# Splitting a GeLU gate and an output combine into blocks inside the scan loops of a recurrent group

## The chip, the cores and the metric

The kernel runs on the eight cores of one Trainium2 chip. Each core computes one of the eight sequences of the batch, and the cores do not talk to each other. The time of a run is the device time of the slowest core in microseconds (us); the time of a kernel is the median over its runs.

The engines of a core that matter here are TensorE (PE, matmuls into PSUM), ScalarE (ACT, functions such as Exp and Ln), VectorE (DVE, products, sums, scans) and SyncE (SP, which starts transfers). Each runs its own instructions in program order and waits on semaphores for the others.

## The reference

One encoder layer on 4096 positions of 1024 channels: a norm, one projection, two groups of heads side by side (attention and a recurrent group), an output projection and a feed-forward part. The change lies in the recurrent group alone:

```python
def rglru_direction(xc, w_r, b_r, w_i, b_i, lam, reverse):
    r = jax.nn.sigmoid(block_diag_linear(xc, w_r, b_r))
    i = jax.nn.sigmoid(block_diag_linear(xc, w_i, b_i))
    log_a = -LRU_C * r * jax.nn.softplus(-lam)
    a = jnp.exp(log_a)
    u = jnp.sqrt(-jnp.expm1(2.0 * log_a)) * (i * xc)
    # h[t] = a[t] * h[t-1] + u[t]   (or from the end, if reverse)
...
    xc = centred_depthwise_conv(xf, conv_w, conv_b)
    h_fwd = rglru_direction(xc, ..., reverse=False)
    h_bwd = rglru_direction(xc, ..., reverse=True)
    y = jax.nn.gelu(gr) * (h_fwd + h_bwd)
```

`xr` and `gr` are two slices, 512 channels each, of the projection. Only `y` leaves the group.

## The kernel before

The program is written out engine by engine in one stream. A helper, `S.op`, keeps for each tile who wrote and who read it last and puts a semaphore wait in front of an instruction where that is needed. So the order of the source is the order on each engine, and nothing reorders it.

The stages, each closed by a barrier over all engines, are: norm and transpose of `x`; the recurrent group; the projections of V, q and k; attention; output projection and feed-forward.

The recurrent group makes four passes, `c` = 0 to 3, one for each 128 channels (the partitions), with all 4096 positions along the free dimension in eight blocks of `TB` = 512. One pass does this:

1. Projection (L386, L390): for each block, eight matmuls each for `xr` and `gr`. ScalarE copies the results from PSUM to `XRp` (fp32, L393) and `Gb` (bf16, L395).
2. Convolution (L398, L403): four VectorE operations over 4096 columns from `XRp` to `XC`; ScalarE then makes a bf16 copy `XCb` (L406).
3. GeLU of `Gb`, in the tanh form written as g times a sigmoid, which is made of Exp, Ln and Exp: three VectorE operations (L408 to L411), three ScalarE activations (L412 to L414) and one VectorE product (L415), each over 4096 columns. The space of `XRp`, no longer needed, holds the intermediate `T1`. The result goes back to `Gb`.
4. For each direction `d`, first a sigmoid loop over the blocks (two matmuls, L425 and L427; two sigmoids on ScalarE, L429 and L432; a VectorE product, L435), then an exponent loop over the blocks: A (L442), A2 (L445), Ln (L448) and Exp (L450) on ScalarE, then the product U (L451) and the scan (L455 forward, L461 backward) on VectorE. Tiles `tA`, `tA2` and `tU` are double. The forward scan writes `Hf`, the backward one writes `HBv`, which again is the space of `XRp`.
5. Combine: `Hf` + `HBv` (L465) and the product with `Gb` into `mixL` (L467), each over 4096 columns.

Sigmoid and the Exp/Ln pair need different function tables on ScalarE; a table load (ACT_TABLE_LOAD) stands in front of the first activation of each loop. The next pass can copy into `XRp` only when L465 has read it, and into `Gb` only when L467 has.

Of the kernel before, what the change touches and what calls it, by code (L numbers as in the profile page):

```python
# [28 lines left out]
GELU_C1 = 2.0 * math.sqrt(2.0 / math.pi)  # L29
GELU_C2 = GELU_C1 * 0.044715  # L30
# [115 lines left out]
def build_nc(stage=99, dbg=None):  # L146
# [33 lines left out]
    with es:  # L180
        S = Sched(nc, es)
        pe, act, dve, pool, sp = S.pe, S.act, S.dve, S.pool, S.sp

        def sbuf(st, name, shape, dt, side="right"):
            return st.enter_context(nc.sbuf_tensor("sb_" + name, list(shape), dt, side=side))
# [11 lines left out]
        ones_b = lsbuf(es, "ones_b", [P, P], BF16)  # L197
# [103 lines left out]
        with st1:  # L301
# [55 lines left out]
            with st1b:  # L357
# [8 lines left out]
                tA2 = [sbuf(st1b, "tA2_%d" % i, [P, TB], F32) for i in range(2)]  # L366
                tU = [sbuf(st1b, "tU_%d" % i, [P, TB], F32) for i in range(2)]
                Rb = sbuf(st1b, "Rb", [P, T], BF16)
                IXb = sbuf(st1b, "IXb", [P, T], BF16)
                R_Rb = [Res() for _ in range(NB)]; R_IX = [Res() for _ in range(NB)]  # L370
                pz = [psum(st1b, "pz%d" % i, [P, TB], F32) for i in range(4)]
# [7 lines left out]
                for c in range(4):  # L379
# [22 lines left out]
                    for tap in range(1, 4):  # L402
# [1 line left out]
                            out=XC[:], in0=XRp[:, tap:tap + T], scalar=prm[:, cw0 + tap:cw0 + tap + 1], in1=XC[:],  # L404
                            op0=ALU.mult, op1=ALU.add), reads=[R_XR, R_XC, R_prm], writes=[R_XC])
                    S.op(act, lambda e: e.copy(out=XCb[:], in_=XC[:]), reads=[R_XC], writes=[R_XCb])  # L406
                    T1 = XRp[:, 2:T + 2]
                    S.op(dve, lambda e: e.tensor_tensor(out=T1, in0=Gb[:], in1=Gb[:], op=ALU.mult), reads=[R_Gb, R_XC], writes=[R_XR])  # L408
                    S.op(dve, lambda e: e.tensor_scalar(out=T1, in0=T1, scalar1=GELU_C2, scalar2=GELU_C1, op0=ALU.mult, op1=ALU.add),
                         reads=[R_XR], writes=[R_XR])  # L410
                    S.op(dve, lambda e: e.tensor_tensor(out=T1, in0=T1, in1=Gb[:], op=ALU.mult), reads=[R_XR, R_Gb], writes=[R_XR])  # L411
                    S.op(act, lambda e: e.activation(out=T1, in_=T1, func=AF.Exp, scale=-1.0), reads=[R_XR], writes=[R_XR])  # L412
                    S.op(act, lambda e: e.activation(out=T1, in_=T1, func=AF.Ln, bias=1.0), reads=[R_XR], writes=[R_XR])
                    S.op(act, lambda e: e.activation(out=T1, in_=T1, func=AF.Exp, scale=-1.0), reads=[R_XR], writes=[R_XR])  # L414
                    S.op(dve, lambda e: e.tensor_tensor(out=Gb[:], in0=Gb[:], in1=T1, op=ALU.mult), reads=[R_XR, R_Gb], writes=[R_Gb])  # L415
                    HBv = XRp
                    for d in range(2):
                        m_r = d * 8 + c
                        m_i = d * 8 + 4 + c
                        col = d * 4 + c  # L420
                        order = list(range(NB)) if d == 0 else list(range(NB - 1, -1, -1))
                        for bi, b in enumerate(order):
                            blk = slice(b * TB, (b + 1) * TB)
                            pr, pi_ = bi % 2, 2 + bi % 2
                            S.op(pe, lambda e, pr=pr, blk=blk: e.matmul(pz[pr][:], lhsT=wbd[:, m_r, :], rhs=XCb[:, blk], start=True, stop=True),  # L425
                                 reads=[R_wbd, R_XCb], writes=[R_pz[pr]])
                            S.op(pe, lambda e, pi_=pi_, blk=blk: e.matmul(pz[pi_][:], lhsT=wbd[:, m_i, :], rhs=XCb[:, blk], start=True, stop=True),  # L427
                                 reads=[R_wbd, R_XCb], writes=[R_pz[pi_]])
                            S.op(act, lambda e, pr=pr, blk=blk: e.activation(out=Rb[:, blk], in_=pz[pr][:], func=AF.Sigmoid,  # L429
                                                                             bias=prm[:, PC_BR + col:PC_BR + col + 1]),  # L430
                                 reads=[R_pz[pr], R_prm], writes=[R_Rb[b]])
                            S.op(act, lambda e, pi_=pi_, blk=blk: e.activation(out=IXb[:, blk], in_=pz[pi_][:], func=AF.Sigmoid,  # L432
                                                                               bias=prm[:, PC_BI + col:PC_BI + col + 1]),
                                 reads=[R_pz[pi_], R_prm], writes=[R_IX[b]])
                            S.op(dve, lambda e, blk=blk: e.tensor_tensor(out=IXb[:, blk], in0=IXb[:, blk], in1=XC[:, blk], op=ALU.mult),  # L435
                                 reads=[R_IX[b], R_XC], writes=[R_IX[b]])
                        for bi, b in enumerate(order):
                            blk = slice(b * TB, (b + 1) * TB)
                            k2 = bi % 2
                            A, A2, U = tA[k2], tA2[k2], tU[k2]  # L440
# [12 lines left out]
                            if d == 0:
                                init = 0.0 if b == 0 else Hf[:, b * TB - 1:b * TB]
                                S.op(dve, lambda e, blk=blk, init=init, A=A, U=U: e.tensor_tensor_scan(  # L455
                                    out=Hf[:, blk], data0=A[:], data1=U[:], initial=init, op0=ALU.mult, op1=ALU.add),
                                     reads=[rA, rU, R_Hf], writes=[R_Hf])
                            else:
                                lo, hi = 2 + b * TB, 2 + (b + 1) * TB
                                init = 0.0 if bi == 0 else HBv[:, hi:hi + 1]  # L460
                                S.op(dve, lambda e, lo=lo, hi=hi, init=init, A=A, U=U: e.tensor_tensor_scan(  # L461
                                    out=HBv[:, hi - 1:lo - 1:-1], data0=A[:, ::-1], data1=U[:, ::-1], initial=init,
                                    op0=ALU.mult, op1=ALU.add),
                                     reads=[rA, rU, R_XR], writes=[R_XR])
                    S.op(dve, lambda e: e.tensor_tensor(out=Hf[:], in0=Hf[:], in1=HBv[:, 2:T + 2], op=ALU.add),  # L465
                         reads=[R_Hf, R_XR], writes=[R_Hf])
                    S.op(dve, lambda e, c=c: e.tensor_tensor(out=mixL[:, c, :], in0=Hf[:], in1=Gb[:], op=ALU.mult),  # L467
                         reads=[R_Hf, R_Gb], writes=R_mix[4 + c])
                S.barrier()
            if stage <= 2:  # L470
                return nc
# [63 lines left out]
        with st2:  # L535
            NPT = 4
            NSL = 3
            PT = [sbuf(st2, "PT%d" % i, [P, 2, TB], BF16) for i in range(NPT)]
            accb = [sbuf(st2, "accb0", [P, 2, TB], BF16)] * 2
            acc32 = sbuf(st2, "acc32", [P, 2, TB], F32)  # L540
# [300 lines left out]
```

How the kernel before makes its waits and increments, by code:

```python
    def wait(self, tok):  # L57
        sem, val = tok[0], tok[1]
        k = tok[3]
        if self.seen.get(k, 0) >= val:
            return
        self.e.wait_ge(sem, val)
        self.seen[k] = val
# [47 lines left out]
    def op(self, eng, fn, reads=(), writes=(), inc=True):  # L111
        self._deps(eng, reads, writes)
        ins = fn(eng.e)
        if inc:
            eng.cnt += 1
            ins.then_inc(eng.sem, 1)
            tok = (eng.sem, eng.cnt, eng, eng.name)
        else:
            tok = (eng.sem, eng.cnt + 1, eng, eng.name)
        self._record(tok, reads, writes)
        return ins
# [1 line left out]
    def dma(self, q, out, in_, dsem, reads=(), writes=()):  # L123
        self._deps(q, reads, writes)
        ins = q.e.dma_start(out=out, in_=in_)
        dsem.cnt += 16
        ins.then_inc(dsem.sem, 16)
        tok = (dsem.sem, dsem.cnt, None, id(dsem))
        self._record(tok, reads, writes)
        return ins
```

## Time and profile before

| | us |
|---|---|
| median of 3 runs | 3770.82 |
| lowest and highest run | 3768.06, 3870.85 |
| the profiled execution | 3772.37 |
| its span, slowest core | 3770.9 |
| span of the fastest core | 3750.0 |
| VectorE busy over the span | 1849.9 (49%) |
| ScalarE busy over the span | 1856.3 (49%) |
| TensorE busy over the span (matmuls) | 2633.3 (70%) |

A row of the order of time gives start, duration, engine, line, operation, tiles, shapes and count; in brackets stands how long the engine was idle before it and what released it. Durations of single instructions on one engine can overlap a little where the second waits for nothing.

### The profile page before, as it was taken

What the parts mean: (1) busy time and instruction counts of PE and PEld (TensorE: products, weight loads), DVE (VectorE), ACT (ScalarE), POOL (GpSimd) and SP (SyncE); (2) the same over time, 40 slices, a digit from 0 to 9 for tenths busy, and PEclk for the clock granted to TensorE, in tenths of its full rate; (3) what the DMA queues carried; (4) which work ended last, traced back from release to release, by engine and by line L of the source; (5) the groups of instructions that cost most, each with busy time, mean ns of one, the idle gap of its engine ahead of it and who ended that gap; (6) DMA issues with size and microseconds to landing.
All of it is one profiled execution on the core that took longest, in us unless ns stands there. A gap on an engine that the chain in (4) does not pass through costs nothing.

```text
span 3770.9 us, 37545 instructions; the slowest of 8 cores (3750.0 to 3770.9 us)
## 1 busy us (share of the span) xinstructions
PE 2633.3 (70%) x11003; PEld 969.2 (26%) x11206; DVE 1849.9 (49%) x2110; ACT 1856.3 (49%) x2340; POOL 14.6 (0%) x34
## 2 busy tenths in 40 slices
PE   0334333398777777777777777757898988988989
PEld 0211101163111111111111111113343443433434
DVE  1455565511766676667667776652213222222222
ACT  1364764611777777777877777751111111111121
POOL 0000000000000000000000000000000000000000
PEclk9966666599888888888888888878999999989989
DMA  6575000000000000000000000015233342343332
GB/s 125 145 113 82 0 6 0 6 17 26 13 1 1 1 1 1 1 1 1 1 1 1 1 1 1 1 58 155 90 101 112 102 122 78 101 123 101 101 101 90
DMA packets 222639, 186.62 MB, mean 49 GB/s; under 512 B 22100, under 2 KB 204500, under 8 KB 221432
## 3 DMA queue, kind: packets, MB, share of 16 engines
q1 hardware_dynamic: 220856, 159.03, 14.1%
q0 software_dynamic: 1584, 25.17, 4.8%
q8 instruction: 96, 1.57, 0.2%
q14 instruction: 103, 0.84, 0.1%
HBM read 192.55 MB, written 41.44 MB: 62 GB/s over the span
## 4 chain that ended last, share of the span: by engine, by line
PE 54%; DVE 16%; ACT 15%; issue 10%; DMA 5%; DVEq 0%; ACTq 0%; SPq 0%; POOL 0%; POOLq 0%
PE ps_ps_o L582 11%; PE ps_pg L734 8%; PE ps_pu L738 8%; PE ps_po L749 8%; PE ps_ps_s L561 5%; DVE ps_ps_s L567 3%; PE ps_pq L514 3%; PE ps_po L700 3%; ACT sb_PT L570 2%; DVE sb_accb L592 2%; PE ps_ps_s L606 2%; DMA sb_hblk<-x 2%; PE ps_pq L490 2%; DVE sb_acc L598 2%; ACT sb_PT L574 2%
## 5 line engine op out<-in xcount | busy, mean ns | idle before, releaser
L582 PE MATMUL ps_ps_o<-sb_PT,sb_Vt 128*128 128x512 bf16 x1965 | 678.9, 427 | 349.4 <-ACT sb_PT L570 143.3
L574 ACT ACTIVATE sb_PT<-ps_ps_s,sb_strip 128x1024 bf16<-128x1024 f32 x840 | 869.5, 1152 | 43.7 <-PE ps_ps_s L561 30.1
L561 PE MATMUL ps_ps_s<-sb_qT,sb_kT 64*128 64x512 bf16 x2048 | 437.6, 424 | 85.3 <-ACT sb_rz L608 39.4
L592 DVE TENSOR_TENSOR sb_accb<-sb_accb,sb_PT 128x1024 bf16<-128x1024 bf16 x512 | 353.2, 690 | 71.4 <-ACT sb_PT L574 51.5
L742 DVE TENSOR_TENSOR sb_actT<-ps_pu,sb_sg 128x512 bf16<-128x512 f32 x176 | 121.8, 692 | 507.8 <-PE ps_pu L738 487.7
L741 ACT ACTIVATE sb_sg<-ps_pg 128x512 f32<-128x512 f32 x176 | 105.1, 597 | 474.5 <-PE ps_pg L734 474.4
L749 PE MATMUL ps_po<-sb_wd,sb_actT 128*128 128x512 bf16 x1384 | 303.9, 379 | 1.3
L570 ACT ACTIVATE sb_PT<-ps_ps_s 128x1024 bf16<-128x1024 f32 x184 | 188.3, 1023 | 211.1 <-DVE ps_ps_s L567 182.4
L582 PEld LDWEIGHTS ps_ps_o<-sb_PT,sb_Vt 128*128 128x128 bf16 x2048 | 128.5, 99 | 625.9 <-issue 625.9
L598 DVE TENSOR_TENSOR sb_acc<-sb_acc,sb_accb 128x1024 f32<-128x1024 f32 x224 | 274.5, 1225 | 24.0 <-DVE sb_accb L592 0.9
L561 PEld LDWEIGHTS ps_ps_s<-sb_qT,sb_kT 64*128 64x128 bf16 x2048 | 101.3, 94 | 629.5 <-issue 629.5
L567 DVE TENSOR_TENSOR ps_ps_s<-ps_ps_s,sb_strip 128x1024 f32<-128x1024 f32 x184 | 222.9, 1226 | 34.8 <-PE ps_ps_s L561 34.8
L425 PE MATMUL ps_pz<-sb_XCb,sb_wbd 128*128 128x512 bf16 x61 | 34.8, 570 | 251.6 <-ACT sb_Rb L429 175.0
L589 DVE TENSOR_TENSOR sb_accb<-sb_PT 128x1024 bf16<-128x1024 bf16 x256 | 176.6, 690 | 41.4 <-ACT sb_PT L574 24.2
L734 PE MATMUL ps_pg<-sb_mixA,sb_wg 128*128 128x512 bf16 x688 | 183.9, 388 | 12.5 <-DVE sb_mixL L720 10.6
L734 PE MATMUL ps_pg<-sb_mixL,sb_wg 128*128 128x512 bf16 x688 | 184.5, 389 | 0.8
L738 PE MATMUL ps_pu<-sb_mixA,sb_wu 128*128 128x512 bf16 x688 | 182.1, 385 | 0.8
L749 PEld LDWEIGHTS ps_po<-sb_wd,sb_actT 128*128 128x128 bf16 x1408 | 137.7, 98 | 166.2
L738 PE MATMUL ps_pu<-sb_mixL,sb_wu 128*128 128x512 bf16 x688 | 179.2, 380 | 0.8
L754 ACT ACTIVATE sb_junk<-sb_hblk 128x1024 bf16<-128x1024 f32 x32 | 33.8, 1056 | 267.0 <-DVE sb_hblk L752 267.0
L610 DVE TENSOR_TENSOR sb_oo<-sb_oo,sb_rz 128x1024 f32<-128x1024 f32 x32 | 39.2, 1225 | 192.2 <-ACT sb_rz L609 192.2
L700 PE MATMUL ps_po<-sb_wout,sb_mixA 128*128 128x512 bf16 x256 | 76.3, 427 | 77.0 <-DVE sb_hblk L703 62.9
(116 smaller groups left out, 2653.2 us busy)
## 6 DMA issues: line engine op xcount, KB each, us to landing
sb_wg<-w_gate_b SPq DMA_DIRECT2D x88, 512.0 KB, 4.1
sb_wu<-w_up_b SPq DMA_DIRECT2D x88, 512.0 KB, 5.0
sb_xt<-x SPq DMA_DIRECT2D x32, 512.0 KB, 3.3
sb_hblk<-x SPq DMA_DIRECT2D x32, 512.0 KB, 6.4
out<-sb_ot SPq DMA_DIRECT2D x32, 512.0 KB, 2.7
w_gate_b<-w_gate POOLq DMA_DIRECT2D x4, 1408.0 KB, 15.7
w_up_b<-w_up POOLq DMA_DIRECT2D x4, 1408.0 KB, 13.3
w_down_b<-w_down POOLq DMA_DIRECT2D x11, 512.0 KB, 5.5
```

Source lines behind the costliest of these rows:

```text
L561: S.op(pe, lambda e, w=w, rows=rows: e.matmul(ps_s[sl][:, w, :], lhsT=kT[rows, h, ktl], rhs=qT[rows, h, qblk], start=True, stop=True), rea ...
L567: S.op(dve, lambda e: e.tensor_tensor(out=ps_s[sl][:], in0=ps_s[sl][:], in1=strip32[:, h, J:J - TB:-1].unsqueeze(1).to_broadcast([P, 2, TB ...
L570: S.op(act, lambda e: e.activation(out=PT[pl][:], in_=ps_s[sl][:], func=AF.Exp), reads=[R_sl[sl]], writes=[R_PT[pl]])
L574: S.op(act, lambda e: e.activation(out=PT[pl][:], in_=ps_s[sl][:], func=AF.Exp, bias=strip32[:, h, cc:cc + 1]), reads=[R_sl[sl], R_strip], ...
L582: S.op(pe, lambda e, w=w: e.matmul(ps_o[:, w, :], lhsT=Vt[:, kt, h * P:(h + 1) * P], rhs=PT[pl][:, w, :], start=(kt == 0), stop=(kt == NT ...
L589: S.op(dve, lambda e: e.tensor_tensor(out=accb[ab][:], in0=PT[pp][:], in1=PT[pl][:], op=ALU.add), reads=[R_PT[pp], R_PT[pl]], writes=[R_ac ...
L592: S.op(dve, lambda e: e.tensor_tensor(out=accb[ab][:], in0=accb[ab][:], in1=PT[pl][:], op=ALU.add), reads=[R_PT[pl], R_acc[ab]], writes=[R ...
L598: S.op(dve, lambda e: e.tensor_tensor(out=acc32[:], in0=acc32[:], in1=accb[ab][:], op=ALU.add), reads=[R_acc[ab], R_a32], writes=[R_a32])
L700: S.op(pe, lambda e, e_=e_, pp=pp, tok=tok, cols=cols: e.matmul(po[pp][:], lhsT=mixs[e_ // 4][:, e_ % 4, tok], rhs=wout[:, e_, cols], star ...
L734: S.op(pe, lambda e, j=j, pp=pp, ws=ws, fc=fc: e.matmul(pg[pp][:], lhsT=wg[ws][:, j, fc], rhs=mixs[j // 4][:, j % 4, blk], start=(j == 0), ...
L738: S.op(pe, lambda e, j=j, pp=pp, ws=ws, fc=fc: e.matmul(pu[pp][:], lhsT=wu[ws][:, j, fc], rhs=mixs[j // 4][:, j % 4, blk], start=(j == 0), ...
L749: S.op(pe, lambda e, f=f, pp=pp, s=s, cols=cols: e.matmul(po[pp][:], lhsT=actT[:, f, s * P:(s + 1) * P], rhs=wd[:, f, cols], start=(f == 0 ...
```

## The change

In step 3 the seven GeLU operations over 4096 columns become a function `gelu_block(b)` over 512 columns, with a resource `R_T1[b]` for each block's part of `XRp` and a new bf16 tile `GG` for the result, so that `Gb` keeps the plain gate. The function is called in the forward exponent loop, right after each block's scan. In step 5 the two operations over 4096 columns become two over 512 columns, right behind each block's backward scan; the product reads `GG`. Two variables, `DEPTH` and `FILLER`, are defined ahead of attention; `FILLER` is false, and `DEPTH` is set to the value that it had.

```diff
+                GG = sbuf(st1b, "GG", [P, T], BF16)
+                R_GG = [Res() for _ in range(NB)]; R_T1 = [Res() for _ in range(NB)]
...
-                    T1 = XRp[:, 2:T + 2]
-                    S.op(dve, lambda e: e.tensor_tensor(out=T1, in0=Gb[:], in1=Gb[:], op=ALU.mult), reads=[R_Gb, R_XC], writes=[R_XR])
...
-                    S.op(dve, lambda e: e.tensor_tensor(out=Gb[:], in0=Gb[:], in1=T1, op=ALU.mult), reads=[R_XR, R_Gb], writes=[R_Gb])
+                    def gelu_block(b):
+                        blk = slice(b * TB, (b + 1) * TB)
+                        T1 = XRp[:, 2 + b * TB:2 + (b + 1) * TB]
+                        rT = R_T1[b]
+                        S.op(dve, lambda e: e.tensor_tensor(out=T1, in0=Gb[:, blk], in1=Gb[:, blk], op=ALU.mult),
+                             reads=[R_Gb, R_XC, R_XR], writes=[rT])
+                        S.op(dve, lambda e: e.tensor_scalar(out=T1, in0=T1, scalar1=GELU_C2, scalar2=GELU_C1, op0=ALU.mult, op1=ALU.add),
+                             reads=[rT], writes=[rT])
+                        S.op(dve, lambda e: e.tensor_tensor(out=T1, in0=T1, in1=Gb[:, blk], op=ALU.mult), reads=[rT, R_Gb], writes=[rT])
+                        S.op(act, lambda e: e.activation(out=T1, in_=T1, func=AF.Exp, scale=-1.0), reads=[rT], writes=[rT])
+                        S.op(act, lambda e: e.activation(out=T1, in_=T1, func=AF.Ln, bias=1.0), reads=[rT], writes=[rT])
+                        S.op(act, lambda e: e.activation(out=T1, in_=T1, func=AF.Exp, scale=-1.0), reads=[rT], writes=[rT])
+                        S.op(dve, lambda e: e.tensor_tensor(out=GG[:, blk], in0=Gb[:, blk], in1=T1, op=ALU.mult),
+                             reads=[rT, R_Gb, R_XR], writes=[R_GG[b]])
...
                                      reads=[rA, rU, R_Hf], writes=[R_Hf])
+                                gelu_block(b)
                             else:
...
                                      reads=[rA, rU, R_XR], writes=[R_XR])
-                    S.op(dve, lambda e: e.tensor_tensor(out=Hf[:], in0=Hf[:], in1=HBv[:, 2:T + 2], op=ALU.add),
-                         reads=[R_Hf, R_XR], writes=[R_Hf])
-                    S.op(dve, lambda e, c=c: e.tensor_tensor(out=mixL[:, c, :], in0=Hf[:], in1=Gb[:], op=ALU.mult),
-                         reads=[R_Hf, R_Gb], writes=R_mix[4 + c])
+                                S.op(dve, lambda e, blk=blk, lo=lo, hi=hi: e.tensor_tensor(out=Hf[:, blk], in0=Hf[:, blk], in1=HBv[:, lo:hi], op=ALU.add),
+                                     reads=[R_Hf, R_XR], writes=[R_Hf])
+                                S.op(dve, lambda e, blk=blk, c=c: e.tensor_tensor(out=mixL[:, c, blk], in0=Hf[:, blk], in1=GG[:, blk], op=ALU.mult),
+                                     reads=[R_Hf, R_GG[b]], writes=[R_mix[4 + c][b]])
```

How the order on the engines moves, at two places. The first is ScalarE in the forward exponent loop, from the first block into the second. The kernel before (in brackets the semaphores that an instruction waits on: s_act is ScalarE's own, s_dve VectorE's):

```order
L442 ACTIVATE sb_tA_0<-sb_Rb,sb_cst 128x512 [waits s_act]
L445 ACTIVATE sb_tA2_0<-sb_Rb,sb_cst 128x512
L448 ACTIVATE sb_tA2_0<-sb_tA2_0 128x512 [waits s_act]
L450 ACTIVATE sb_tA2_0<-sb_tA2_0 128x512 [waits s_act]
L442 ACTIVATE sb_tA_1<-sb_Rb,sb_cst 128x512
```

The changed kernel at the same place, where the same four activations stand at L450 to L458:

```order
L450 ACTIVATE sb_tA_0<-sb_Rb,sb_cst 128x512 [waits s_act]
L453 ACTIVATE sb_tA2_0<-sb_Rb,sb_cst 128x512
L456 ACTIVATE sb_tA2_0<-sb_tA2_0 128x512 [waits s_act]
L458 ACTIVATE sb_tA2_0<-sb_tA2_0 128x512 [waits s_act]
L418 ACTIVATE sb_XRp<-sb_XRp 128x512 [waits s_dve]
L419 ACTIVATE sb_XRp<-sb_XRp 128x512 [waits s_act]
L420 ACTIVATE sb_XRp<-sb_XRp 128x512 [waits s_act]
L450 ACTIVATE sb_tA_1<-sb_Rb,sb_cst 128x512
```

GeLU's three activations of the first block now stand between the two blocks, the first of them with a wait on VectorE. On VectorE in the same loop of the changed kernel (U is L459, the scan L463, printed under the name of a related operation):

```order
L459 TENSOR_TENSOR sb_tU_0<-sb_tA2_0,sb_IXb 128x512 [waits s_act,s_dve]
L463 SCALAR_TENSOR_TENSOR sb_Hf<-sb_tA_0,sb_tU_0 128x512 [waits s_dve]
L413 TENSOR_TENSOR sb_XRp<-sb_Gb 128x512
L415 TENSOR_SCALAR sb_XRp<-sb_XRp 128x512 [waits s_dve]
L417 TENSOR_TENSOR sb_XRp<-sb_XRp,sb_Gb 128x512 [waits s_dve]
L421 TENSOR_TENSOR sb_GG<-sb_Gb,sb_XRp 128x512 [waits s_act]
L459 TENSOR_TENSOR sb_tU_1<-sb_tA2_1,sb_IXb 128x512 [waits s_act]
```

Before, U and the scan of each block stood alone there. GeLU's three VectorE operations come behind the scan of their block, and the product into `GG` behind GeLU's activations and ahead of the next U. The second place is VectorE at the end of the backward loop of a pass, before:

```order
L461 SCALAR_TENSOR_TENSOR sb_XRp<-sb_tA,sb_XRp,sb_tU 128x512 [waits s_dve]
L451 TENSOR_TENSOR sb_tU<-sb_tA_1,sb_IXb 128x512 [waits s_act]
L461 SCALAR_TENSOR_TENSOR sb_XRp<-sb_tA,sb_XRp,sb_tU 128x512 [waits s_dve]
L465 TENSOR_TENSOR sb_Hf<-sb_Hf,sb_XRp 128x4096 [waits s_dve]
L467 TENSOR_TENSOR sb_mixL<-sb_Hf,sb_Gb 128x4096 [waits s_dve]
```

And in the changed kernel, where the next pass's convolution (L400) follows:

```order
L459 TENSOR_TENSOR sb_tU<-sb_tA_1,sb_IXb 128x512 [waits s_act]
L470 SCALAR_TENSOR_TENSOR sb_XRp<-sb_tA,sb_XRp,sb_tU 128x512 [waits s_dve]
L474 TENSOR_TENSOR sb_Hf<-sb_Hf,sb_XRp 128x512 [waits s_dve]
L476 TENSOR_TENSOR sb_mixL<-sb_Hf,sb_GG 128x512 [waits s_dve]
L400 TENSOR_SCALAR sb_XC<-sb_XRp,sb_prm 128x4096 [waits s_act]
```

The sum and the product of 4096 columns are gone; each block has its own of 512 columns behind its scan.

## Rows read from the trace of the kernel before

**Rows 1.** The page: its first line.
```profile
span 3770.9 us, 37545 instructions; the slowest of 8 cores (3750.0 to 3770.9 us)
```

**Rows 2.** Busy time by stretch: pass 1 to the next, and the last pass.
```profile
core 6: us, PE busy (x) PEld busy (x) DVE busy (x) ACT busy (x) POOL busy (x), PEclk, DMA share, GB/s
343.60:479.60 136.00, 46.69 (x159) 16.13 (x161) 82.51 (x59) 87.32 (x120) 0.97 (x2) 0.65 0.06 12
617.40:734.60 117.20, 18.94 (x37) 3.55 (x34) 82.50 (x58) 78.82 (x105) 0.00 (x0) 0.52 0.00 0
```

**Rows 3.** Order of time, pass 1, GeLU: start, us, engine, line, operation [idle before].
```profile
359.92 3.60 ACT L406 CAST sb_XCb<-sb_XC 128x4096 bf16<-128x4096 f32 x1 [14.65 <-DVE sb_XC L403]
359.93 4.43 DVE L408 TENSOR_TENSOR sb_XRp<-sb_Gb 128x4096 f32<-128x4096 bf16 x1
...
363.67 0.59 PE L425 MATMUL ps_pz<-sb_XCb,sb_wbd 128*128 128x512 bf16 x1 [19.13 <-ACT sb_XCb L406]
...
364.47 2.30 DVE L409 TENSOR_SCALAR sb_XRp<-sb_XRp 128x4096 f32<-128x4096 f32 x1
...
366.87 4.43 DVE L411 TENSOR_TENSOR sb_XRp<-sb_XRp,sb_Gb 128x4096 f32<-128x4096 f32 x1
371.39 3.62 ACT L412 ACTIVATE sb_XRp<-sb_XRp 128x4096 f32<-128x4096 f32 x1 [7.87 <-DVE sb_XRp L411]
...
378.81 3.62 ACT L414 ACTIVATE sb_XRp<-sb_XRp 128x4096 f32<-128x4096 f32 x1
382.44 1.28 ACT L429 ACT_TABLE_LOAD   x1
...
383.74 0.69 ACT L429 ACTIVATE sb_Rb<-ps_pz,sb_prm 128x512 bf16<-128x512 f32 x1
```

**Rows 4.** Order of time, pass 1, forward exponent loop, second block.
```profile
397.08 0.70 ACT L442 ACTIVATE sb_tA<-sb_Rb,sb_cst 128x512 f32<-128x512 bf16 x1
...
398.49 0.63 ACT L448 ACTIVATE sb_tA<-sb_tA 128x512 f32<-128x512 f32 x1
399.21 0.63 ACT L450 ACTIVATE sb_tA<-sb_tA 128x512 f32<-128x512 f32 x1
399.75 0.71 ACT L442 ACTIVATE sb_tA<-sb_Rb,sb_cst 128x512 f32<-128x512 bf16 x1
399.94 0.69 DVE L451 TENSOR_TENSOR sb_tU<-sb_tA,sb_IXb 128x512 f32<-128x512 f32 x1 [0.57 <-ACT sb_tA L450]
...
400.74 1.28 DVE L455 TENSOR_TENSOR_SCAN sb_Hf<-sb_tA,sb_Hf,sb_tU 128x512 f32<-128x512 f32 x1
```

**Rows 5.** Order of time, pass 1, backward loop and the next pass's start.
```profile
430.77 0.69 DVE L451 TENSOR_TENSOR sb_tU<-sb_tA,sb_IXb 128x512 f32<-128x512 f32 x1 [3.47 <-ACT sb_tA L450]
...
450.15 1.28 DVE L461 TENSOR_TENSOR_SCAN sb_XRp<-sb_tA,sb_XRp,sb_tU 128x512 f32<-128x512 f32 x1
451.54 4.43 DVE L465 TENSOR_TENSOR sb_Hf<-sb_Hf,sb_XRp 128x4096 f32<-128x4096 f32 x1
456.06 0.59 ACT L393 COPY sb_XRp<-ps_pz 128x512 f32<-128x512 f32 x1 [6.80 <-DVE sb_Hf L465]
456.07 4.42 DVE L467 TENSOR_TENSOR sb_mixL<-sb_Hf,sb_Gb 128x4096 bf16<-128x4096 f32 x1
456.79 3.57 PE L386 MATMUL ps_pz<-sb_nT,sb_wxr 128*128 128x512 bf16 x8 [23.93 <-ACT sb_XRp L393]
460.59 0.58 ACT L395 CAST sb_Gb<-ps_pz 128x512 bf16<-128x512 f32 x1 [3.94 <-DVE sb_mixL L467]
...
461.32 1.89 PE L390 MATMUL ps_pz<-sb_nT,sb_wgr 128*128 128x512 bf16 x8 [0.96 <-ACT sb_Gb L395]
```

**Rows 6.** Order of time, feed-forward stage: a table load behind a wait.
```profile
2587.72 1.28 ACT L741 ACT_TABLE_LOAD   x1 [13.90 <-PE ps_pg L734]
```

**Rows 7.** Order of time, pass 1, sigmoid loop: four products without waits.
```profile
386.94 2.49 DVE L435 TENSOR_TENSOR sb_IXb<-sb_IXb,sb_XC 128x512 bf16<-128x512 bf16 x4
```

**Rows 8.** Groups by line and form, VectorE, up to 735 us (busy us, mean ns).
```profile
L329 DVE TENSOR_SCALAR sb_nb<-sb_xt,sb_stat 128x1024 bf16<-128x1024 f32 x32 | 23.8, 744 | 27.7 <-ACT sb_stat L326 27.7
```

More of the change, by code:

```diff
@@ L406, in build_nc @@
                     S.op(act, lambda e: e.copy(out=XCb[:], in_=XC[:]), reads=[R_XC], writes=[R_XCb])
-                    T1 = XRp[:, 2:T + 2]
-                    S.op(dve, lambda e: e.tensor_tensor(out=T1, in0=Gb[:], in1=Gb[:], op=ALU.mult), reads=[R_Gb, R_XC], writes=[R_XR])
-                    S.op(dve, lambda e: e.tensor_scalar(out=T1, in0=T1, scalar1=GELU_C2, scalar2=GELU_C1, op0=ALU.mult, op1=ALU.add),
-                         reads=[R_XR], writes=[R_XR])
-                    S.op(dve, lambda e: e.tensor_tensor(out=T1, in0=T1, in1=Gb[:], op=ALU.mult), reads=[R_XR, R_Gb], writes=[R_XR])
@@ L412, in build_nc @@
-                    S.op(act, lambda e: e.activation(out=T1, in_=T1, func=AF.Exp, scale=-1.0), reads=[R_XR], writes=[R_XR])
-                    S.op(act, lambda e: e.activation(out=T1, in_=T1, func=AF.Ln, bias=1.0), reads=[R_XR], writes=[R_XR])
-                    S.op(act, lambda e: e.activation(out=T1, in_=T1, func=AF.Exp, scale=-1.0), reads=[R_XR], writes=[R_XR])
-                    S.op(dve, lambda e: e.tensor_tensor(out=Gb[:], in0=Gb[:], in1=T1, op=ALU.mult), reads=[R_XR, R_Gb], writes=[R_Gb])
+                    def gelu_block(b):
[12 more added lines that the diff above has]
+                             reads=[rT, R_Gb, R_XR], writes=[R_GG[b]])
@@ L537, in build_nc @@
             NSL = 3
+            DEPTH = 2
+            FILLER = False
             PT = [sbuf(st2, "PT%d" % i, [P, 2, TB], BF16) for i in range(NPT)]
@@ L584, in emit_PV @@
                          reads=[R_v[kt], R_PT[pl]], writes=[R_o], inc=(w == 1))
+                if FILLER:
+                    fs = (g + DEPTH + 1) % NSL
+                    S.op(pe, lambda e: e.matmul(ps_s[fs][:, 0, :], lhsT=ones_b[:], rhs=PT[pl][:, 0, :], start=True, stop=True),
+                         reads=[R_const, R_PT[pl]], writes=[R_sl[fs]], inc=False)
                 j = kt % 4
```

## The prediction

> **What bounds the kernel now.** I read the time by stage first. The span is 3770.9 us [rows 1]. The edit touches only the recurrent group, four passes over channel chunks, the last of which ends at 734.6 us [rows 2]. In one pass of 136.0 us, counted from one convolution to the next, VectorE is busy 82.5 us and ScalarE 87.3 us [rows 2]: neither is full, and together they exceed the pass by only 34 us. So these two engines mostly take turns, and what counts is the length of the chain of hand-overs, not the sum of work. The rest of the kernel runs behind a barrier after this stage and should only shift.
>
> Then I read pass 1 in order of time, in three places. The GeLU: from 359.93 to 382.43 us three VectorE operations, then three ScalarE activations, each over 4096 columns, stand ahead of the first sigmoid, which starts at 383.74 [rows 3]. The cast that the sigmoid matmuls need had ended at 363.52, and the first of these matmuls started at 363.67; ScalarE, which runs in program order, was simply not free for their results. The forward loop: ScalarE runs four activations per block and starts the next block at once, A at 397.08 and again at 399.75, so a block costs 2.67 us; VectorE's product U and its scan (399.94 to 402.02) lie beneath the next block's activations [rows 4]. The end of a pass: backward loop, then the sum over 4096 columns from 451.54, on which the next pass's first copy waits until 456.06, then the product into `mixL`, on which the copy into `Gb` waits until 460.59 [rows 5].
>
> **The sum. Part one, GeLU leaves the place before the sigmoids.** The first sigmoid now needs only the cast, one matmul and the table load. The matmul takes 0.59 us from 363.67 [rows 3]. The load comes after the wait and not ahead of it: at 2587.72 a load stands behind 13.90 us of waiting for TensorE [rows 6]. So the load runs from about 364.35, lasts 1.28, and the first sigmoid starts at about 365.65 instead of 383.74: 18.1 us saved per pass. Were the load ahead of the wait, it would be 18.9; I take 18.1. The number of table loads does not change, since GeLU's Exp and Ln move into a loop that uses Exp and Ln already.
>
> **Part two, GeLU enters the forward loop.** This is the large term. In program order ScalarE has the four activations of block b, then GeLU's three for block b, then those of block b+1. GeLU's first activation waits for VectorE's third GeLU operation, which stands behind U and scan of the same block, and U waits for ScalarE's fourth activation. So nothing of block b+1 can start on ScalarE while VectorE works on block b: the overlap of the old loop is gone and all of it becomes one chain. The addition per block, from the start of the fourth activation to the start of GeLU's last:
> - activation to U, 399.21 to 399.94: 0.73; U to scan, 399.94 to 400.74: 0.80 [rows 4];
> - scan 1.28 [rows 4]; the first GeLU operation has nothing to wait for, and four such operations on end take 2.49 us [rows 7], a pitch of (2.49 - 0.69) / 3 = 0.60, so it starts 0.09 before the scan ends: 1.19;
> - first GeLU product: 512 columns like U, so 0.69, and 0.11 until the next dependent operation (0.80 - 0.69): 0.80;
> - scale and shift over 512 columns does not occur in the trace. 4096 columns take 2.30 [rows 3], and 1024 columns of a near relative take 0.744 [rows 8]. The line through both gives 0.49 at 512. If fixed cost is as in products (0.692 - 512 x 1.04 ns = 0.16) it is 0.43; at the rate of a product 0.69. I take 0.45, nearest to its own 4096 row, and 0.11: 0.56;
> - second GeLU product 0.69 and 0.09 to ScalarE (the hand-over at 371.30 to 371.39 [rows 3]): 0.78;
> - Exp to Ln and Ln to Exp over 512 columns, each the 0.72 from 398.49 to 399.21 [rows 4]: 1.44.
>
> Sum 0.73 + 0.80 + 1.19 + 0.80 + 0.56 + 0.78 + 1.44 = 6.30 us. From the last Exp to the next block's A the 0.54 of now (399.21 to 399.75) remains. A block goes from 2.67 to about 8.97, all eight: 50.4 us added per pass. The product into `GG` (0.69) lies beneath the next block's activations and costs nothing; uncovered it would be 0.8 x 8 = 6.4 per pass. Bounds: without the overlaps and with the scale operation at 0.69 a block adds 6.6; with all VectorE gaps at 0.05 it adds 6.1. That is plus 10 and minus 6 us over the kernel.
>
> **Part three, the end of a pass.** In the backward loop VectorE gains a sum and a product of 512 columns per block. Its block is then U to scan 0.80, scan to sum 1.28 + 0.11, sum to product 0.80, product to the next U 0.60 (no wait in between): 3.59 against 2.67 on ScalarE, so VectorE sets the pace. The first U stands at 430.77 [rows 5]. The first scan has no carried value and is about 0.05 shorter, so U of block 2 is at 434.3 and U of the last at 434.3 + 6 x 3.59 = 455.8; the last scan at 456.6 instead of 450.15: 6.5 later. The last sum is then short: it ends at 456.6 + 1.39 + 0.69 = 458.7, and the next pass starts 2.7 us later than the 456.06 of now. Its `Gb` copies no longer wait, since `GG` holds the gate; TensorE's gap between 460.36 (456.79 + 3.57) and 461.32 [rows 5] goes, about 1.0 per pass. Net +1.7 for three passes. The last pass ends behind its product: 456.6 + 1.39 + 0.80 + 0.69 = 459.5 where it now takes 456.07 + 4.42 = 460.5: -1.0. Together +4.1.
>
> Total: 4 x (50.4 - 18.1) + 4.1 = 133 us. The profiled execution took 3772.4 us (span 3770.9 and 1.5 around it), within 0.1% of the median 3770.8. Forecast 3772 + 133 = **3905 us**, 3.5% slower. `DEPTH`, `FILLER` and the extra tiles do not change any later instruction, so cost nothing.
>
> **The skill against the trace.** The neighbouring engines do leave bubbles, ScalarE waiting 7.87 us for the VectorE part of GeLU and VectorE idle while ScalarE runs its part [rows 3]. The Trainium skill ("Perfetto Trace Analysis", section "Optimizing Scalar/DVE Operations") says that where ScalarE and VectorE are not saturated but cause bubbles elsewhere, breaking up instructions may let work finish sooner. By it this edit would gain; that result is the first rival below, and the trace bears the condition out (neither is saturated), but not the hand-over that the new order makes.
>
> **Rivals.** (1) *The split overlaps, no slower.* If ScalarE's next block ran beneath VectorE's GeLU work, a block would cost ScalarE's own pitch: 2.67 plus three activations, 0.72 + 0.72 + 0.54 = 1.98. That adds 8 x 1.98 = 15.8 per pass in place of 50.4: 4 x (15.8 - 18.1) + 4.1 = -5, or 3767 us. It decides for no loss where a block adds under 2.1 us, and for under 2% where it adds under 4.5. For it: both engines are half idle. Against: each queue is in program order, and ScalarE's next activations stand behind GeLU's wait. Chance 0.03.
>
> (2) *Only the splitting itself is paid.* If U and scan stayed hidden, a pass would carry the old GeLU chain of 22.5 us (359.93 to 382.43) plus eight small operations in place of each large one: two products 2 x (8 x 0.69 - 4.43) = 2.2, the scale 8 x 0.45 - 2.30 = 1.3, three activations 3 x (8 x 0.63 - 3.62) = 4.3, so 30.3: 4 x (30.3 - 18.1) + 4.1 = 53, or 3825 us. It needs VectorE to work on GeLU before U, which the order denies. Chance 0.03. The Trainium skill ("VectorE: DVE Perf Modes", section "The TRN2 errata — SBUF-src ops pay a fixed extra latency per instruction") charges a split by just such a fixed cost per tile and advises 512 elements or more, which these blocks have; by that rule alone the loss would be this case's.
>
> (3) *TensorE stays slow in the projections.* It idles longer ahead of them. Its group of eight matmuls takes 3.57 us at the low level just after idleness and 1.89 later [rows 5]. If all eleven groups left in a pass's start ran slow, where one to three do now, 9 more groups at 1.68 cost 15 us in three passes: 3905 + 45 = 3950 us. Against: TensorE idles about 24 us ahead of them already [rows 5], and the level does rise afterwards. Chance 0.05.
>
> **How the numbers follow.** The lockstep chain has 0.89. Its own range is 3885 to 3925: the 6.1 to 6.6 per block, 0.8 us per pass for the table load, some 10 us for which groups of matmuls fall in TensorE's slow stretch, and about 10 us between executions. The range of 3880 to 3930 adds a little on both sides for what the rows don't show; it leaves out the three rivals, 0.11 together. A run of this kernel can be told from no change at about 2% (75 us, 3846): rivals 1 and 2 lie within it, the others are slower. Faster by over 2%: 0.01; within: 0.06; slower: 0.93.
>
> **What would show it.** Right: in the forward loop ScalarE's A activations about 9 us apart, with GeLU's first Exp waiting about 4.2 us for VectorE in every block (0.73 + 0.80 + 1.19 + 0.80 + 0.56 + 0.78 less the 0.63 that the Exp ahead of it runs); VectorE idle about 2.3 us ahead of each `GG` product and 2 us ahead of each U; first sigmoid some 5.8 us after the cast starts; U about 3.6 us apart in the backward loop; no wait of `Gb`'s copies for `mixL`; passes near 169 us. Wrong: A activations 5 us apart, or VectorE's GeLU operations starting before the scan of their block, or later stages whose length differs by more than a few us.

## The result, and the profile after

The changed kernel is slower: 1.0387 times the kernel before, 95% interval 1.033 to 1.0444. Its profiled execution took 3900.9 us against 3772.4 us, which is 3.4%; its span is 3899.4 us where it was 3770.9 [rows 1]. In many executions of all these kernels the cores of one die, sometimes of both, ran at a lower clock and took some 50 to 250 us longer; the ratios leave these out, but one of 3956.4 us is in the 1.0387. The other three that went into it lie between 3898.2 and 3901.7 us, and the eight of the kernel before between 3763.9 and 3772.7, which makes 1.035.

The first line of the page of the changed kernel:

```profile
span 3899.4 us, 37978 instructions; the slowest of 8 cores (3881.5 to 3899.4 us)
```

**Where the time went.** Busy time by stretch, first for one pass of the recurrent group (pass 1, from one convolution to the next) and for everything behind that group; columns as in [rows 2]:

```profile
core 6: us, PE busy (x) PEld busy (x) DVE busy (x) ACT busy (x) POOL busy (x), PEclk, DMA share, GB/s
374.50:545.60 171.10, 47.80 (x160) 16.48 (x162) 88.07 (x100) 92.18 (x141) 0.00 (x0) 0.60 0.01 3
...
864.10:3899.40 3035.30, 2400.52 (x10120) 876.23 (x10310) 1457.45 (x1803) 1456.45 (x1728) 0.00 (x0) 0.89 0.16 47
```

The stretch behind the group in the kernel before, in the same view:

```profile
734.70:3770.90 3036.20, 2406.97 (x10120) 878.52 (x10310) 1457.70 (x1803) 1455.33 (x1728) 0.00 (x0) 0.89 0.16 47
```

The later stages take the same time, 3035.3 and 3036.2 us, at the same granted clock of 0.89. The whole difference lies in the group, which now ends at 864.1 instead of 734.7 us. A pass has grown from 136.0 to 171.1 us. VectorE and ScalarE are busy only 5.6 and 4.9 us more in it [rows 2]; the other 30 us are idle time on both.

**The forward loop**, order of time, from one block's A to the next (compare [rows 4]):

```profile
416.52 0.71 ACT L450 ACTIVATE sb_tA<-sb_Rb,sb_cst 128x512 f32<-128x512 bf16 x1
...
418.65 0.63 ACT L458 ACTIVATE sb_tA<-sb_tA 128x512 f32<-128x512 f32 x1
419.38 0.69 DVE L459 TENSOR_TENSOR sb_tU<-sb_tA,sb_IXb 128x512 f32<-128x512 f32 x1 [1.97 <-ACT sb_tA L458]
420.18 1.28 DVE L463 TENSOR_TENSOR_SCAN sb_Hf<-sb_tA,sb_Hf,sb_tU 128x512 f32<-128x512 f32 x1
421.38 0.67 DVE L413 TENSOR_TENSOR sb_XRp<-sb_Gb 128x512 f32<-128x512 bf16 x1
422.16 0.43 DVE L415 TENSOR_SCALAR sb_XRp<-sb_XRp 128x512 f32<-128x512 f32 x1
422.69 0.69 DVE L417 TENSOR_TENSOR sb_XRp<-sb_XRp,sb_Gb 128x512 f32<-128x512 f32 x1
423.48 0.63 ACT L418 ACTIVATE sb_XRp<-sb_XRp 128x512 f32<-128x512 f32 x1 [4.19 <-DVE sb_XRp L417]
424.20 0.63 ACT L419 ACTIVATE sb_XRp<-sb_XRp 128x512 f32<-128x512 f32 x1
424.92 0.63 ACT L420 ACTIVATE sb_XRp<-sb_XRp 128x512 f32<-128x512 f32 x1
425.45 0.71 ACT L450 ACTIVATE sb_tA<-sb_Rb,sb_cst 128x512 f32<-128x512 bf16 x1
425.65 0.69 DVE L421 TENSOR_TENSOR sb_GG<-sb_Gb,sb_XRp 128x512 bf16<-128x512 bf16 x1 [2.27 <-ACT sb_XRp L420]
```

One block takes 425.45 - 416.52 = 8.93 us, where it took 2.67. The reader sees the whole chain: U, the scan and the three GeLU operations pass on VectorE one behind the other while ScalarE idles for 4.19 us; then GeLU's three activations pass on ScalarE, and only then does the next block begin. The product into `GG` (L421) lies beneath the next block's A. Summed over the recurrent group, the waits say the same (waiting engine and line, releaser, us in total, times, longest):

```profile
ACT sb_XRp L418 <- DVE sb_XRp L417: 134.6, 32, 4.6
...
DVE sb_tU L459 <- ACT sb_tA L458: 83.3, 36, 3.8
...
DVE sb_GG L421 <- ACT sb_XRp L420: 72.6, 32, 2.3
```

The first row is a wait that the kernel before had only four times, for 7.87 us each [rows 3]. It now comes 32 times, once for each block.

**The start of the sigmoids**, order of time (compare [rows 3]):

```profile
390.83 3.60 ACT L408 CAST sb_XCb<-sb_XC 128x4096 bf16<-128x4096 f32 x1 [14.65 <-DVE sb_XC L405]
...
395.25 1.28 ACT L437 ACT_TABLE_LOAD   x1 [0.81 <-PE ps_pz L433]
...
396.54 0.69 ACT L437 ACTIVATE sb_Rb<-ps_pz,sb_prm 128x512 bf16<-128x512 f32 x1
```

The first sigmoid comes 5.71 us after the cast starts, where it came 23.82 us after.

**The end of a pass**, order of time, from the first U of the backward loop into the next projection (compare [rows 5]):

```profile
494.08 0.69 DVE L459 TENSOR_TENSOR sb_tU<-sb_tA,sb_IXb 128x512 f32<-128x512 f32 x1 [3.47 <-ACT sb_tA L458]
...
519.11 0.68 DVE L459 TENSOR_TENSOR sb_tU<-sb_tA,sb_IXb 128x512 f32<-128x512 f32 x1
519.90 1.28 DVE L470 TENSOR_TENSOR_SCAN sb_XRp<-sb_tA,sb_XRp,sb_tU 128x512 f32<-128x512 f32 x1
521.29 0.69 DVE L474 TENSOR_TENSOR sb_Hf<-sb_Hf,sb_XRp 128x512 f32<-128x512 f32 x1
522.07 0.59 ACT L395 COPY sb_XRp<-ps_pz 128x512 f32<-128x512 f32 x1 [5.18 <-DVE sb_Hf L474]
...
522.55 0.59 ACT L397 CAST sb_Gb<-ps_pz 128x512 bf16<-128x512 f32 x1
522.80 3.57 PE L388 MATMUL ps_pz<-sb_nT,sb_wxr 128*128 128x512 bf16 x8 [27.50 <-ACT sb_XRp L395]
...
526.16 2.81 PE L392 MATMUL ps_pz<-sb_nT,sb_wgr 128*128 128x512 bf16 x8
...
528.81 1.89 PE L388 MATMUL ps_pz<-sb_nT,sb_wxr 128*128 128x512 bf16 x8
```

The next pass's first copy comes 27.99 us after the first U, where it came 25.29 us after. The copies into `Gb` no longer wait for the product into `mixL`.

### The profile page after: what moved, and what is told of

The parts are those of the page before. It is cut to its first block, busy times and chain, and to the rows that moved or that the text cites. A ratio compares the mean times of both kernels' runs of the same rounds, so it can differ in the third digit from the quotient of the medians.

```text
span 3899.4 us, 37978 instructions; the slowest of 8 cores (3881.5 to 3899.4 us)
## 1 busy us (share of the span) xinstructions
PE 2623.4 (67%) x11003; PEld 966.8 (25%) x11206; DVE 1872.0 (48%) x2278; ACT 1876.8 (48%) x2424; POOL 14.7 (0%) x34
## 4 chain that ended last, share of the span: by engine, by line
PE 53%; DVE 19%; ACT 14%; issue 9%; DMA 4%; DVEq 0%; ACTq 0%; SPq 0%; POOL 0%; POOLq 0%
PE ps_ps_o L593 10%; PE ps_pg L749 8%; PE ps_pu L753 8%; PE ps_po L764 8%; PE ps_ps_s L572 5%; DVE ps_ps_s L578 3%; PE ps_pq L523 3%; PE ps_po L715 3%; DVE sb_accb L607 2%; ACT sb_PT L581 2%; PE ps_ps_s L621 2%; DMA sb_hblk<-x 2%; DVE sb_acc L613 2%; ACT sb_PT L585 2%; PE ps_pq L499 2%
```

## The experiments

The theory: each engine works in program order, so the place of GeLU's operations ties ScalarE and VectorE into one chain for each block, and the length of that chain is the loss. The rivals: the many small operations cost the time; the combine in the backward loop does; the engines hinder each other when both are busy. In the edits below `...` stands for lines left out, and operations are shortened to formulas.

**One: GeLU's VectorE operations ahead of U.** The changed kernel, with the function cut in two (`gelu_pre`: the three VectorE operations; `gelu_post`: the activations and the product) and the first part called earlier.

```diff
+                            if d == 0:
+                                gelu_pre(b)
                             S.op(dve, ... U[:] = A2[:] * IXb[:, blk] ...)
                             if d == 0:
                                 ... scan ...
-                                gelu_block(b)
+                                gelu_post(b)
```

> The changed kernel with one thing moved: the first three GeLU operations of a block stand on VectorE ahead of U and the scan of that block instead of behind them. Same instructions, same sizes. Theory (one chain of hand-overs in program order): VectorE does the three operations while ScalarE runs the block's four exponent activations, so GeLU's first Exp waits for nothing; the forward loop's period falls from 8.93 us in the changed kernel to ScalarE's own 4.65 us, 8 x 4.28 x 4 = 137 us come back, about 3765 us, no change against the kernel before. Rival (the cost lies in the number of small operations): nothing comes back, about 3900 us. Rival (the two engines hinder each other when both are busy): period clearly over 4.65 us, so that between 3765 and 3900 us results.

Measured: 0.9994 of the kernel before, interval 0.9981 to 1.0007. The whole loss is gone with no instruction removed. Order of time in the forward loop of this kernel, on core 6 (L455 is A, L463 the fourth activation, L423 GeLU's first):

```profile
398.96 0.71 ACT L455 ACTIVATE sb_tA<-sb_Rb,sb_cst 128x512 f32<-128x512 bf16 x1
399.16 0.69 DVE L426 TENSOR_TENSOR sb_GG<-sb_Gb,sb_XRp 128x512 bf16<-128x512 bf16 x1 [0.15 <-ACT sb_XRp L425]
...
401.88 0.63 ACT L423 ACTIVATE sb_XRp<-sb_XRp 128x512 f32<-128x512 f32 x1 [0.16 <-DVE sb_XRp L417]
...
403.86 0.71 ACT L455 ACTIVATE sb_tA<-sb_Rb,sb_cst 128x512 f32<-128x512 bf16 x1
```

The wait of 4.19 us has become 0.16. The block takes 4.90 us and not the 4.65 expected: the product into `GG` waits for the activation before it, and the next block's three operations stand behind that product, so this short chain still paces ScalarE a little. Both rivals fall: there are as many small operations as in the changed kernel (its extra tiles, `DEPTH` and `FILLER` are here too), and both engines are busy at once without longer instructions.

**Two: the same wait taken away from ScalarE's side.** The changed kernel with VectorE's U, scan and three GeLU operations in their places, but GeLU's activations behind the next block's exponents, and the product into `GG` one block later.

```diff
+                            if d == 0 and b > 0:
+                                gelu_act(b - 1)
                             S.op(dve, ... U[:] = A2[:] * IXb[:, blk] ...)
                             if d == 0:
                                 ... scan ...
                                 gelu_block(b)          # the three VectorE operations only
+                                if b > 0:
+                                    gelu_prod(b - 1)
+                                if b == NB - 1:
+                                    gelu_act(b)
+                                    gelu_prod(b)
```

> The changed kernel with one thing moved on ScalarE: GeLU's three activations of a block stand behind the next block's four exponent activations. VectorE keeps U, scan and the three GeLU operations in the changed kernel's order; the product into GG follows one block later. Theory (the wait in ScalarE's program order is the cost, and it does not matter from which side it is taken away): period 4.65 us in the forward loop, plus some 2 us per pass at its end, where the last block's GeLU has nothing ahead of it: 4 x (2.67 + 7 x 4.65 + 4.0 - 21.4 - 18.1) + 4 = about 3 us, 3775 us. Rival (the place of the three operations on VectorE behind the scan is what costs): stays near 3900 us.

Measured: 1.0038, interval 1.0005 to 1.0071. Six of the eight runs that are left lie between 3776.4 and 3782.3 us, the other two at 3802.0 and 3814.8; their median is 3779.4 against 3772.4 for the kernel before beside it, or 7 us more where 3 were expected. Order of time in its forward loop, on core 7 (L459 is A, L467 the fourth activation, L422 GeLU's first of the block before):

```profile
386.46 0.63 ACT L422 ACTIVATE sb_XRp<-sb_XRp 128x512 f32<-128x512 f32 x1 [1.91 <-DVE sb_XRp L417]
...
402.33 0.71 ACT L459 ACTIVATE sb_tA<-sb_Rb,sb_cst 128x512 f32<-128x512 bf16 x1
...
404.46 0.63 ACT L467 ACTIVATE sb_tA<-sb_tA 128x512 f32<-128x512 f32 x1
...
405.00 0.61 ACT L422 ACTIVATE sb_XRp<-sb_XRp 128x512 f32<-128x512 f32 x1
...
406.96 0.70 ACT L459 ACTIVATE sb_tA<-sb_Rb,sb_cst 128x512 f32<-128x512 bf16 x1
...
418.55 0.63 ACT L422 ACTIVATE sb_XRp<-sb_XRp 128x512 f32<-128x512 f32 x1 [2.23 <-DVE sb_XRp L417]
```

The period is 4.63 us, ScalarE does not wait from one of these blocks to the next, and nearly all of the loss is gone here too. So it is neither the place of the three operations on VectorE nor that of the activations on ScalarE by itself: it is the two together, which leave neither engine anything else to do. ScalarE waits at two places of a pass: 1.91 us in the second block, where VectorE has only begun with the first one's operations, and 2.23 us behind the loop, where the last block's GeLU has nothing ahead of it. The expectation has a price for the second alone; the first comes to 7.6 us in four passes, enough for what lies above the expected 3.

**Three: half the dose.** As in the first experiment, but in the odd blocks only; the even ones keep the changed kernel's order.

```diff
+                            if d == 0 and b % 2 == 1:
+                                gelu_pre(b)
...
+                                if b % 2 == 0:
+                                    gelu_pre(b)
+                                gelu_post(b)
```

> The changed kernel with GeLU's three VectorE operations ahead of U in the odd blocks only; the even blocks keep them behind the scan. Half the dose of the suspected wait. Theory (each block pays its own hand-over and nothing else): even blocks 8.93 us, odd ones 4.65 us, so half of the 137 us between the changed kernel and the one with all eight blocks moved: 3765 + 68 = 3833 us. Rival (one waiting block lets the next one catch up, or several waits in a row add to each other): clearly nearer to 3765 or to 3900 us.

Measured: 1.0148, interval 1.003 to 1.0265. The three runs that are left took 3834.7, 3834.9 and 3842.9 us where 3833 were expected; the interval is wide because the kernel before ran between 3770.6 and 3814.0 beside it. Order of time, ScalarE alone, on core 0 (L455 is A, L423 GeLU's first):

```profile
412.21 0.70 ACT L455 ACTIVATE sb_tA<-sb_Rb,sb_cst 128x512 f32<-128x512 bf16 x1
...
415.13 0.63 ACT L423 ACTIVATE sb_XRp<-sb_XRp 128x512 f32<-128x512 f32 x1 [0.16 <-DVE sb_XRp L417]
417.11 0.70 ACT L455 ACTIVATE sb_tA<-sb_Rb,sb_cst 128x512 f32<-128x512 bf16 x1
...
424.06 0.63 ACT L423 ACTIVATE sb_XRp<-sb_XRp 128x512 f32<-128x512 f32 x1 [4.19 <-DVE sb_XRp L417]
426.04 0.71 ACT L455 ACTIVATE sb_tA<-sb_Rb,sb_cst 128x512 f32<-128x512 bf16 x1
```

An odd block takes 417.11 - 412.21 = 4.90 us and the even one behind it 8.93, with waits of 0.16 and 4.19. These are the two kernels' own periods. Each block pays its own hand-over; nothing is caught up later.

**Four: the split GeLU in its old place.** The changed kernel with the split operations ahead of the first sigmoids, first part for all blocks, then second part for all blocks.

```diff
+                    for b in range(NB):
+                        gelu_pre(b)
+                    for b in range(NB):
+                        gelu_post(b)
...
-                                gelu_block(b)
```

> The changed kernel with the split GeLU put back ahead of the first sigmoids: first the three VectorE operations of all eight blocks, then for each block the three activations and the product. Combine split as in the changed kernel. Theory (splitting itself costs nothing on the chain when the blocks overlap): ScalarE runs 24 activations with a mean pitch of 0.66 us right behind the cast, 15.8 us, first sigmoid about 21 us after the cast starts where the kernel before takes 23.8; 4 x -2.9 + 4 = about -8, 3762 us. Rival (only the splitting is paid, a fixed cost for each small operation): 7.8 us more GeLU chain in each pass, 3772 + 31 + 4 = 3807 us.

Measured: 0.9977, interval 0.9965 to 0.9989; the median of the seven runs that are left is 3761.8 us, as expected. Order of time of the cast and the first sigmoid:

```profile
355.67 3.61 ACT L408 CAST sb_XCb<-sb_XC 128x4096 bf16<-128x4096 f32 x1 [14.93 <-DVE sb_XC L405]
...
376.32 0.69 ACT L446 ACTIVATE sb_Rb<-ps_pz,sb_prm 128x512 bf16<-128x512 f32 x1
```

From cast to sigmoid it takes 20.65 us, with 56 small operations, where seven large ones took 23.82 [rows 3]. So splitting does what it can do, as long as one block can be on ScalarE while the next is on VectorE. The small operations cost more in sum, but the chain gets shorter.

**Five and six: the two halves of the change apart.** The GeLU split alone (one sum and one product over 4096 columns at the end of a pass, reading `GG`), and the combine split alone (on the kernel before, reading `Gb`).

```diff
-                                S.op(dve, ... Hf[:, blk] = Hf[:, blk] + HBv[:, lo:hi] ...)
-                                S.op(dve, ... mixL[:, c, blk] = Hf[:, blk] * GG[:, blk] ...)
+                    S.op(dve, ... Hf[:] = Hf[:] + HBv[:, 2:T + 2] ...)
+                    S.op(dve, ... mixL[:, c, :] = Hf[:] * GG[:] ...)
```

> The changed kernel with the combine taken back to one sum and one product over 4096 columns at the end of a pass; the GeLU stays split in the forward loop. Theory: the loss lies in the forward loop, so the time stays near the changed kernel's 3900 us, some 4 us lower because the backward loop is again paced by ScalarE at 2.67 us a block but the next pass again waits for a sum of 4.43 us: about 3896 us. Rival (the combine in the backward loop, paced by VectorE at 3.58 us a block, is a main part of the loss): 8 x 0.91 x 4 = 29 us lower, about 3870 us.

```diff
+                                S.op(dve, ... Hf[:, blk] = Hf[:, blk] + HBv[:, lo:hi] ...)
+                                S.op(dve, ... mixL[:, c, blk] = Hf[:, blk] * Gb[:, blk] ...)
-                    S.op(dve, ... Hf[:] = Hf[:] + HBv[:, 2:T + 2] ...)
-                    S.op(dve, ... mixL[:, c, :] = Hf[:] * Gb[:] ...)
```

> The kernel before with only the combine split into the backward loop; the GeLU stays over 4096 columns ahead of the sigmoids. Theory: plus 2.7 us at the start of each of three passes, minus 1.0 because the Gb copies wait less, minus 1.0 at the last pass: about 4 us over the kernel before, 3774 us, not to be told from it. Rival (the combine is a main part of the loss): plus 29 us, about 3800 us.

Measured: 1.032 (1.0296 to 1.0343) for the GeLU alone, three of its runs between 3889 and 3893 us, and 1.0000 (0.9948 to 1.0051) for the combine alone, four of whose runs lie between 3775.3 and 3777.4 us, near the expected 3774. The GeLU carries the loss. It lies 8 to 9 us below the whole change and not 4, since my expectation forgot that `GG` stays: the `Gb` copies need not wait for the product in this kernel either, so only the combine's own 2.7 us in three passes fall away, less 1.0 at the last. That makes 7.1 us, and its recurrent group ends at 856.9 us where the changed kernel's ends at 864.1. Its convolutions start at 372.85 and 540.57 us, 167.7 us apart, against 171.1 in the changed kernel.

**Seven: a version that uses the idle time.** The kernel before with the GeLU where the engines are free: VectorE's part behind each `Gb` copy of the projection, ScalarE's three activations during the convolution, the product behind the convolution. The intermediate lies in `Hf`, and the backward scan writes into `XC`, so that nothing at the end of a pass holds up the next projection.

```diff
                         S.op(act, ... Gb[:, blk] = pz[pg_] ...)
+                        if b < NB - 1:
+                            gelu_pre(b)                  # three VectorE operations into Hf[:, blk]
...
                     S.op(dve, ... XC[:] = XRp * cw0 + bias ...)
+                    gelu_pre(NB - 1)
+                    for fn_, sc_, bi_ in ((AF.Exp, -1.0, 0.0), (AF.Ln, 1.0, 1.0), (AF.Exp, -1.0, 0.0)):
+                        S.op(act, ... Hf[:] = fn_(sc_ * Hf[:] + bi_) ...)
                     for tap in range(1, 4):
...
-                    T1 = XRp[:, 2:T + 2]
-                    S.op(dve, ... T1 = Gb[:] * Gb[:] ...)
...
-                    S.op(dve, ... Gb[:] = Gb[:] * T1 ...)
+                    S.op(dve, ... GG[:] = Gb[:] * Hf[:] ...)
...
-                                    out=HBv[:, hi - 1:lo - 1:-1], ...
+                                    out=outr, ...         # XC, reversed
```

> The kernel before with the GeLU and the end of a pass put where the engines are idle. VectorE's three GeLU operations run block by block behind each Gb copy of the projection, ScalarE's three activations over 4096 columns run during the convolution, the product into GG behind the convolution; the intermediate lies in Hf, the backward scan writes XC, so the next pass's copies into XRp wait neither for the sum nor for the product. Theory (the chain of hand-overs counts, not the sum of work): per pass the first sigmoid 18.1 us earlier, less 2.0 us for one block's GeLU operations inside the convolution; the next pass's first copy 6.7 us and its Gb copies another 1.0 us earlier, less about 2 us because VectorE's sum, product and GeLU operations then reach past the projection: 4 x -16.1 + 3 x -5.6 = -81 us, about 3690 us. Rival (the engines' busy time is what counts): same work as before, no change, 3770 us.

Measured: 0.9772 of the kernel before, interval 0.973 to 0.9814; only two runs are left for it, 3685.5 (the profiled one) and 3686.6 us, and 3690 were expected. Order of time from the end of pass 0, on core 0 (L457 the last exponent activation, L403 the copy into `XRp`, L410 the convolution's start, L416 the three GeLU activations, L422 the cast, L436 the first sigmoid):

```profile
292.49 0.63 ACT L457 ACTIVATE sb_tA<-sb_tA 128x512 f32<-128x512 f32 x1
293.03 0.57 ACT L403 COPY sb_XRp<-ps_pz 128x512 f32<-128x512 f32 x1
...
295.41 4.42 DVE L473 TENSOR_TENSOR sb_Hf<-sb_Hf,sb_XC 128x4096 f32<-128x4096 f32 x1
...
318.00 2.41 DVE L410 TENSOR_SCALAR sb_XC<-sb_XRp,sb_prm 128x4096 f32<-128x4096 f32 x1
...
322.44 11.03 ACT L416 ACTIVATE sb_Hf<-sb_Hf 128x4096 f32<-128x4096 f32 x3 [5.25 <-DVE sb_Hf L387]
...
336.00 3.60 ACT L422 CAST sb_XCb<-sb_XC 128x4096 bf16<-128x4096 f32 x1 [2.53 <-DVE sb_XC L419]
341.71 0.69 ACT L436 ACTIVATE sb_Rb<-ps_pz,sb_prm 128x512 bf16<-128x512 f32 x1
```

The copy follows the last exponent at once, where it waited 6.80 us; the GeLU activations end at 333.47, ahead of the cast at 336.00, for which ScalarE still waits 2.53 us. The same kernel by stretch, pass 1:

```profile
318.00:432.40 114.40, 50.37 (x160) 16.74 (x160) 85.30 (x80) 87.20 (x120) 2.92 (x6) 0.64 0.21 37
```

A pass takes 114.4 us with as much busy time as the 136.0 of before (VectorE 85.3 and 82.5, ScalarE 87.2 and 87.3). So the busy time did not set the length; the order did.

## Why the prediction was right

It said 3905 us, in the range of 3880 to 3930; the profiled execution took 3900.9. By its steps:

- *GeLU out of the old place*: the first sigmoid 18.1 us earlier in each pass. Measured 23.82 - 5.71 = 18.11. The table load did stand behind the wait for TensorE, 0.81 us of it.
- *GeLU in the forward loop*: 6.30 us per block. Measured 8.93 - 2.67 = 6.26. The operation that was missing from the trace, scale and shift over 512 columns, took 0.43 us, the lowest of the three values worked out for it (0.43, 0.49, 0.69); 0.45 had been taken. The product into `GG` lay beneath the next block's activations as said.
- *The end of a pass*: the last scan 6.5 us later and the next copy 2.7. Measured, from the first U, 25.82 against 19.38, which is 6.4, and 27.99 against 25.29, which is 2.7. From the first U to the last, seven blocks took 25.03 us, 3.58 each, where 3.59 were said.
- *The sum*: 133 us. The group ends 129.4 us later and the span is 128.5 us longer. Of the 4 us that lack, 1.5 lie ahead of the first convolution, which starts at 203.98 us where it started at 205.44 (it varies from 203.8 to 206.8 over these kernels), and 1.3 are 0.04 us for each of 32 blocks. The rest lies in the projections: from the first copy to the convolution they got shorter by 2.4, 0.0 and 1.9 us where 1.0 each had been said for the `Gb` copies. The number of groups of matmuls in them that take over 1.89 us, one to three before and two after, moves these by more than that term, so its size is not confirmed.
- *The signs*: GeLU's first Exp waits 4.19 us (4.2 said), VectorE idles 2.27 us ahead of the product into `GG` and 1.97 ahead of U (2.3 and 2). The first three passes took 170.6, 171.1 and 170.4 us; "near 169" was said, though the terms of the sum give 136.0 + 50.4 - 18.1 + 1.7 = 170.0.
- *The first rival* (overlap) did not come in this order, but it is what the first two experiments made, with 4.90 and 4.63 us for a block (4.65 by the rival's sum), at 0.9994 and 1.0038. So the rival's price was about right, and the place of the operations decided against it.
- *The second rival* (only the splitting is paid): the fourth experiment pays for the splitting in full and is not slower. The Trainium skill ("VectorE: DVE Perf Modes", section "The TRN2 errata — SBUF-src ops pay a fixed extra latency per instruction") has a fixed cost for each tile; the trace agrees, eight products of 0.692 us make 5.5 where one took 4.43, but in the fourth experiment overlap won that cost back.
- *The third rival* (TensorE slow through the projections): after 27.50 us of idleness one group of eight took 3.57, the next 2.81 and the third 1.89 us. It did not happen.

The Trainium skill's advice to break up instructions where ScalarE and VectorE cause bubbles ("Perfetto Trace Analysis", section "Optimizing Scalar/DVE Operations") is borne out by the fourth experiment, where the first sigmoid comes 20.65 us after the cast and not 23.82, and not by the change. In these runs it held where the pieces came to stand so that the other engine had something else to do. The seventh experiment does not test it by itself, since it also moves the work and frees tiles.

## What to carry to other kernels

Where engines work in program order, ask of each operation that is moved what stands behind its wait on the same engine, and add up the chain from one iteration's first instruction to the next one's; an operation put in the middle of a loop whose two engines overlap can turn the overlap into a relay, and each crossing in it is paid in every iteration. In this case it was enough to undo the tie on either side, by placing the operations one step earlier on the producer or one iteration later on the consumer: nearly all of the cost went away with the work unchanged. Better still, look for stretches in which the engine idles anyway, here the projection and the convolution, and free the tiles (here `Hf` and `XC`) that let the work go there.

## What the runs showed that was not expected

Little. With the three operations ahead of U the block took 4.90 us and not ScalarE's 4.65, because the product into `GG` and the next block's operations form a chain of their own; with ScalarE's part one block later it took 4.63, but a wait in the second block of each pass had been left out. A GeLU product that starts while the scan ahead of it still runs took 0.667 us in the mean, where the same product behind another product took 0.685 in the first experiment:

```profile
L413 DVE TENSOR_TENSOR sb_XRp<-sb_Gb 128x512 f32<-128x512 bf16 x32 | 21.4, 667 | 0.0
L415 DVE TENSOR_SCALAR sb_XRp<-sb_XRp 128x512 f32<-128x512 f32 x32 | 13.7, 429 | 3.4
```

These are groups by line and form on VectorE in the changed kernel (busy us, mean ns, idle before): the first row is that product, the second the scale and shift whose price had to be bounded.
